# Prompt scores as three rounded products, a later weight split, and 512-column out-projection units

**Profile.** How to read it: one execution, slowest core, us unless ns; L and a number is a source line. 1 busy time by engine, 2 the same in 40 slices (tenths; PEclk the granted TensorE clock), 3 DMA queues, 4 the chain that set the end, 5 groups by cost and what they waited for, 6 DMA issues and landing times.

```text
span 2797.7 us, 58528 instructions
## 1 busy us (share of the span) xinstructions
PE 2670.9 (95%) x23168; PEld 2424.9 (87%) x23168; DVE 1819.1 (65%) x2996; ACT 1343.3 (48%) x2520; POOL 142.3 (5%) x248
## 2 busy tenths in 40 slices
PE   6999998999999999989998999999989999999998
PEld 6998898999999878889997666666989999998877
DVE  4334328888888778633104777775259888887786
ACT  5363216455454434624215777776065555454342
POOL 0000000000000120000011000000000000000210
PEclk9999999999999999999999999999999999999999
DMA  4122212222222876322456777767122222226873
GB/s 151 59 69 70 78 53 72 82 72 77 78 75 72 296 270 200 125 76 86 135 166 221 246 246 250 241 225 255 58 80 70 83 70 77 80 73 201 299 241 131
DMA packets 244836, 385.06 MB, mean 138 GB/s; under 512 B 16201, under 2 KB 144735, under 8 KB 244653
## 3 DMA queue, kind: packets, MB, share of 16 engines
q1 hardware_dynamic: 209776, 283.10, 31.4%
q0 software_dynamic: 25536, 90.69, 9.3%
q10 hardware_dynamic: 9340, 8.66, 1.0%
HBM read 309.74 MB, written 72.64 MB: 137 GB/s over the span
## 4 chain that ended last, share of the span: by engine, by line
PE 79%; DVE 6%; issue 5%; ACT 5%; DMA 4%; SPq 0%; POOL 0%; ACTq 0%; DVEq 0%; POOLq 0%
PE ps L416 20%; PE ps L417 20%; PE ps L418 20%; PE ps L1394 2%; PE ps L1314 2%; PE ps L1386 2%; PE ps L1326 2%; PE ps L1412 2%; PE ps L1358 2%; DMA wd_s<-d_two 1%; PE ps L425 1%; PE ps L426 1%; PE ps L542 1%; ACT k_t L1468 1%; DMA d_two<-wd_s 1%
## 5 line engine op out<-in xcount | busy, mean ns | idle before, releaser
L416 PE MATMUL ps<-w_hi,act_hi 128*128 128x256 f32 x1600 | 460.7, 288 | 7.1 <-issue 2.1
L418 PE MATMUL ps<-w_hi,act_lo 128*128 128x256 f32 x1600 | 454.1, 284 | 0.0
L417 PE MATMUL ps<-w_lo,act_hi 128*128 128x256 f32 x1600 | 453.6, 284 | 0.0
L416 PE MATMUL ps<-t_hi,wa_hi 128*128 128x272 f32 x1408 | 405.9, 288 | 2.4 <-DVE up_u L2119 1.3
L417 PE MATMUL ps<-t_lo,wa_hi 128*128 128x272 f32 x1408 | 405.7, 288 | 0.0
L418 PE MATMUL ps<-t_hi,wa_lo 128*128 128x272 f32 x1408 | 404.3, 287 | 0.0
L416 PEld LDWEIGHTS ps<-w_hi,act_hi 128*128 128x128 f32 x1600 | 305.4, 191 | 17.3 <-issue 10.7
L416 PE MATMUL ps<-b_hi,wa_hi 128*128 128x272 f32 x1056 | 306.7, 290 | 11.5 <-ACT b_sum L1965 7.5
L417 PEld LDWEIGHTS ps<-w_lo,act_hi 128*128 128x128 f32 x1600 | 306.3, 191 | 0.0
L417 PE MATMUL ps<-b_lo,wa_hi 128*128 128x272 f32 x1056 | 306.1, 290 | 0.0
L418 PEld LDWEIGHTS ps<-w_hi,act_lo 128*128 128x128 f32 x1600 | 305.7, 191 | 0.0
(11 more groups left out here) (365 smaller groups left out, 5377.9 us busy)
## 6 DMA issues: line engine op xcount, KB each, us to landing
pk_raw<-in_cache_sb_k_dram SPq DMA_DIRECT2D x128, 384.0 KB, 3.7
w_raw<-in_w_up_dram SPq DMA_DIRECT2D x88, 512.0 KB, 4.9
d_raw<-in_w_down_dram SPq DMA_DIRECT2D x154, 256.0 KB, 3.5
gated<-g_out POOLq DMA_DIRECT2D x44, 544.0 KB, 3.0
gt<-gated SPq DMA_DIRECT2D x44, 288.0 KB, 4.5
pv_hi<-in_cache_sb_v_dram SPq DMA_DIRECT2D x32, 384.0 KB, 4.1
pv_lo<-in_cache_sb_v_dram SPq DMA_DIRECT2D x32, 384.0 KB, 4.1
pv_raw<-in_cache_sb_v_dram SPq DMA_DIRECT2D x32, 384.0 KB, 4.6
```

What stands on the lines that cost most here:

```text
L416: pe.matmul(out, ahi, bhi, start=first, stop=False, **kw)
L417: pe.matmul(out, ahi, blo, start=False, stop=False, **kw)
L418: return pe.matmul(out, alo, bhi, start=False, stop=last, **kw)
```

**Old kernel.**

- time, median of 3 runs: 2801.46 us (2799.75 to 2801.88)
- profiled execution, its own time: 2799.39 us
- its span: 2797.7 us
- granted TensorE clock: 0.987
- TensorE matmul busy: 2670.9 us (95%)
- VectorE busy: 1819.1 us (65%)
- ScalarE busy: 1343.3 us (48%)
- chain that ended last, TensorE's share: 79%

**Reference program.**

```python
def stick_breaking(q, k, v, bias, q_pos, k_pos):
    z = jnp.einsum('bqhd,bkhd->bhqk', q, k, preferred_element_type=jnp.float32) * (SB_HEAD_DIM ** -0.5)
    z = z + bias.astype(jnp.float32)[None, :, None, None]
    mask = k_pos[None, :] < q_pos[:, None]
    log_keep = jnp.where(mask, jax.nn.log_sigmoid(-z), 0.0)
    log_after = lax.cumsum(log_keep, axis=3, reverse=True) - log_keep
    a = jnp.where(mask, jnp.exp(jax.nn.log_sigmoid(z) + log_after), 0.0)
    return jnp.einsum('bhqk,bkhd->bqhd', a.astype(v.dtype), v)

# in reference(), for each layer i (mix: token mixer, mem_out: cross-attention)
xp = xp + jnp.concatenate([mix_p, mem_out_p], axis=-1) @ w_out[i]
xs = xs + jnp.concatenate([mix_s, mem_out_s], axis=-1) @ w_out[i]
```

**Patch.** Queries and keys of a head pair are kept as rounded high halves (ScalarE's copies out of PSUM) and low halves (four new VectorE subtractions, `pair_low`, after VectorE's work on the old pair); a score chunk becomes three rounded products for each head. TensorE waits for the low halves before it reuses a PSUM bank of the pair and before the pair's first scores. The low halves lie where layer 1's first out-projection weights are split to, so that split moves from the end of the input projection to the end of the attention; its raw weights wait in their load buffer, and one page buffer moves. An out-projection unit becomes 512 output columns by half of K, still four units, each adding into the residual.

```diff
         r = Region(phase0)
-        q_t = r("q_t", [P, SEQ])
-        kk_t = r("kk_t", [P, SEQ])
+        q_hi = r("q_hi", [P, SEQ], F32R)
+        kk_hi = r("kk_hi", [P, SEQ], F32R)
...
         s_brk = [r("s_brk0", [96, 2 * P + NQ])]
         stage_at = keep + size([P, NT, MIX]) + size([P, 2, 2 * MEMW])
+        s_brk.append(r("s_brk1", [96, 2 * P + NQ]))
...
         W_OUT1 = 2 + 7 + 4 + 2 + 10
         half_at = w_hi_at + (1 - W_OUT1 % 2) * size([P, KT, UW])
-        spare = [half_at, half_at + 2 * size([P, KT, UW]), w_hi_at + 4 * size([P, KT, UW])]
-        pv_ring = [sb_at("pv_hi", [P, 2, MIX], spare[0]), sb_at("pv_lo", [P, 2, MIX], spare[1]),
-                   sb_at("pv_raw", [P, 2, MIX], spare[2]), pv_own]
+        first_at = w_hi_at + W_OUT1 % 2 * size([P, KT, UW])
+        spare = [half_at, half_at + 2 * size([P, KT, UW]), first_at + 2 * size([P, KT, UW])]
+        pv_ring = [sb_at("pv_first", [P, 2, MIX], spare[2]), sb_at("pv_hi", [P, 2, MIX], spare[0]),
+                   sb_at("pv_lo", [P, 2, MIX], spare[1]), pv_own]
+        r = Region(first_at)
+        q_lo = r("q_lo", [P, SEQ], F32R)
+        kk_lo = r("kk_lo", [P, SEQ], F32R)
+        assert r.at <= first_at + size([P, KT, UW])
...
             v = w[:, bass.ds(c0, UW)].rearrange("(k p) f -> p k f", p=P)
             load_unit(sp, n, v[:, 0:4, :], v[:, 4:8, :], w_raw[:, 0:4, :], w_raw[:, 4:8, :])
+        def load_out(sp, l, u):
+            kh, nh = u % 2, u // 2
+            v = A["w_out"][l][512 * kh:512 * kh + 512, 512 * nh:512 * nh + 512].rearrange("(k p) f -> p k f", p=P)
+            dst = w_raw[:, :, :].rearrange("p (a b) f -> p a (b f)", b=2)
+            load_unit(sp, out0[l] + u, v[:, 0:2, :], v[:, 2:4, :], dst[:, 0:2, :], dst[:, 2:4, :])
+        def wide(w, par):
+            return w[:, par].rearrange("p (a b) f -> p a (b f)", b=2)
...
             act_mem_load(act, l)
             for n in range(1, IN_U[l]):
-                split_hi(act, in0[l] + n + 1, (in0[l] + n + 1) % 2)
+                if l == 0 or n + 1 < IN_U[l]:
+                    split_hi(act, in0[l] + n + 1, (in0[l] + n + 1) % 2)
...
                 if n == 1:
                     dve_mq_norm(dve, l)
-                split_lo(dve, in0[l] + n + 1, (in0[l] + n + 1) % 2)
+                if l == 0 or n + 1 < IN_U[l]:
+                    split_lo(dve, in0[l] + n + 1, (in0[l] + n + 1) % 2)
...
         RING = ring_order()
+        PAIR_JOB = {RING["q", i, j]: 4 * i + j for i in range(NPAIR) for j in range(4)}
...
             sp.wait_ge(in_st, IN_ST)
             sp.wait_ge(w_used, out0[1])
-            sp.wait_ge(w_ok, out0[1] + 1)
...
                 if n >= RT:
                     pe.wait_ge(evac, n - RT + 1)
+                    if n - RT in PAIR_JOB:
+                        pe.wait_ge(qk_lo, PAIR_JOB[n - RT] + 1)
...
                 i, t = BU[u]
                 if u % 8 == 0 and c == 0:
-                    pe.wait_ge(evac, RING["q", i, 3] + 1)
+                    pe.wait_ge(qk_lo, 4 * i + 4)
...
                     pe.wait_ge(bp_sig, Z_BEFORE[u] + 2 * c)
                 k0, n = spans(t)[c]
-                for h in range(2):
-                    rows = slice(h * HD, (h + 1) * HD)
-                    pe.matmul(ps[:, 3 + h, 0:n], q_t[rows, t * P:(t + 1) * P], kk_t[rows, k0:k0 + n],
-                              start=True, stop=True).then_inc(bp_z, 1)
+                halves = [slice(h * HD, (h + 1) * HD) for h in range(2)]
+                for h, rows in enumerate(halves):
+                    pe.matmul(ps[:, 3 + h, 0:n], q_hi[rows, t * P:(t + 1) * P], kk_hi[rows, k0:k0 + n],
+                              start=True, stop=False, skip_group_check=True)
+                for h, rows in enumerate(halves):
+                    pe.matmul(ps[:, 3 + h, 0:n], q_hi[rows, t * P:(t + 1) * P], kk_lo[rows, k0:k0 + n],
+                              start=False, stop=False, skip_group_check=True)
+                for h, rows in enumerate(halves):
+                    pe.matmul(ps[:, 3 + h, 0:n], q_lo[rows, t * P:(t + 1) * P], kk_hi[rows, k0:k0 + n],
+                              start=False, stop=True, skip_group_check=True).then_inc(bp_z, 1)
...
             def pair_turned(i):
                 for j in range(4):
-                    dst = (q_t, kk_t)[j // 2]
+                    dst = (q_hi, kk_hi)[j // 2]
...
                 for i in pair_at(G):
                     pair_turned(i)
+                if G == NG_S - 2:
+                    split_hi(act, out0[1], out0[1] % 2)
...
             dve.wait_ge(bs_kn, 1)
             dve.memset(ps[:, 6, 0:192], 0.0).then_inc(bs_kn, 1)
+            def pair_low(i):
+                for j in range(4):
+                    lo, hi = ((q_lo, q_hi), (kk_lo, kk_hi))[j // 2]
+                    cols = slice((j % 2) * 512, (j % 2 + 1) * 512)
+                    dve.wait_ge(evac, RING["q", i, j] + 1)
+                    dve.tensor_tensor(lo[:, cols], ps[:, RING["q", i, j] % RT, :], hi[:, cols].bitcast(F32),
+                                      ALU.subtract).then_inc(qk_lo, 1)
+            pair_low(0)
...
                     for h in range(2):
                         prompt_left(u, h)
+                for i in pair_at(G):
+                    pair_low(i)
                 if G == 0:
                     dve_mem_lo(dve, 1)
+            dve.wait_ge(bs_av, 4 + NG_S - 3)
+            split_lo(dve, out0[1], out0[1] % 2)
...
             for t in range(NT):
                 pe.wait_ge(out_ev, un * 9 + (t + 1))
-                for k in range(KT):
+                for k in range(HK):
+                    q = HK * (u % 2) + k
                     if t == NPT:
-                        last = mm2(pe, ps[:, t % CB, 0:UW], act_hi[:, k, SEQ:NTOK + NS],
-                                   w_hi[:, par, k, :], w_lo[:, par, k, :], k == 0, k == KT - 1)
+                        last = mm2(pe, ps[:, t % CB, :], act_hi[:, q, SEQ:NTOK + NS],
+                                   wide(w_hi, par)[:, k, :], wide(w_lo, par)[:, k, :], k == 0, k == HK - 1)
                     else:
-                        last = mm3(pe, ps[:, t % CB, 0:UW], act_hi[:, k, tok_cols(t)], act_lo[:, k, tok_cols(t)],
-                                   w_hi[:, par, k, :], w_lo[:, par, k, :], k == 0, k == KT - 1)
+                        last = mm3(pe, ps[:, t % CB, :], act_hi[:, q, tok_cols(t)], act_lo[:, q, tok_cols(t)],
+                                   wide(w_hi, par)[:, k, :], wide(w_lo, par)[:, k, :], k == 0, k == HK - 1)
...
                 else:
                     dve.wait_ge(out_mm, un * 8 + (t + 1))
-                xs = x[0:ROWS[t], t, bass.ds(u * UW, UW)]
+                xs = x[0:ROWS[t], t, 512 * (u // 2):512 * (u // 2) + 512]
                 if t == NPT:
-                    dve.tensor_tensor(xs, xs, ps[0:NS, t % CB, 0:UW], ALU.add).then_inc(row_sum, 1)
+                    dve.tensor_tensor(xs, xs, ps[0:NS, t % CB, :], ALU.add).then_inc(row_sum, 1)
                     dve.wait_ge(row_sum, out_sum0[l] + u + 1)
-                    dve.tensor_tensor(xs, xs, ps[NS:P, t % CB, 0:UW], ALU.add).then_inc(out_ev, 1)
+                    dve.tensor_tensor(xs, xs, ps[NS:P, t % CB, :], ALU.add).then_inc(out_ev, 1)
                 else:
-                    dve.tensor_tensor(xs, xs, ps[:, t % CB, 0:UW], ALU.add).then_inc(out_ev, 1)
+                    dve.tensor_tensor(xs, xs, ps[:, t % CB, :], ALU.add).then_inc(out_ev, 1)
...
                         load_cols(sp, in0[0] + n, win[0], u * UW)
...
-                load_cols(sp, out0[l], A["w_out"][l], 0)
+                load_out(sp, l, 0)
```

More of the change, by code:

```diff
@@ L221, in build @@
         assert r.at <= spare[1] + size([P, KT, UW])
-        s_brk.append(sb_at("s_brk1", [96, 2 * P + NQ], spare[2] + size([P, 2, MIX])))
         r = Region(x_at)
@@ L350, in build @@
                                      "hi", "lo"))
-        evac, x_kept = sem("evac"), sem("x_kept")
+        evac, x_kept, qk_lo = sem("evac"), sem("x_kept"), sem("qk_lo")
         cv_ok, silu_ok, gate_ok, dn_mm, dn_ev = (sem(n) for n in ("cv_ok", "silu_ok", "gate_ok", "dn_mm", "dn_ev"))
@@ L362, in build @@
         st_ld, tl_out = sem("st_ld"), sem("tl_out")
-        bs_n, bs_edge, bs_b = sem("bs_n"), sem("bs_edge"), sem("bs_b")
+        bs_n, bs_b = sem("bs_n"), sem("bs_b")
         st_mm, st_ev, tl_ev = (sem(n) for n in ("st_mm", "st_ev", "tl_ev"))
@@ L1583, in left_of @@
                     new = s_left[:, PAGES * P:PAGES * P + NQ]
-                    dve.tensor_tensor_scan(new[:, ::-1], new[:, ::-1], query_of[0:96, ::-1], 0.0, ALU.mult, ALU.add).then_inc(bs_edge, 1)
-                    dve.wait_ge(bs_edge, G // NGR + 1)
+                    dve.tensor_tensor_scan(new[:, ::-1], new[:, ::-1], query_of[0:96, ::-1], 0.0, ALU.mult, ALU.add).then_inc(bs_scan, 1)
+                    dve.wait_ge(bs_scan, G + G // NGR + 1)
                 dve.tensor_tensor_scan(c[:, ::-1], c[:, ::-1], zero1[0:96, 0:1].broadcast_to([96, 2 * P]),
```

(4 more changed lines are left out.)

**Forecast.** TensorE, busy for 95% of the span, was taken to bound the kernel. Terms: 26 + 2 - 9 - 6 = 13 us slower, so 2813 us, range 2799 to 2830; faster 0.18, same 0.17, slower 0.65.

**Outcome.** Slower: a run takes 0.96% more time than it did.

The changed kernel took 2829.29 us (median; 2820.24 to 2832.06), the kernel before 2801.61 us in the same comparison: ratio 1.0096, 95% interval 1.0080 to 1.0111, so 27.7 us slower, at the upper edge of the stated range. Of its five executions two took 2820 to 2821 us at a mean granted clock of 0.981, three 2829 to 2832 us at 0.978 to 0.980; the trace is of one of the longer ones (2829.59 us).

The account below looks back on a forecast made before the run.

Parts of the forecast that it names:

- The waits: Layer 1's attention: at five changes of head pair, scores start 5.3 us later behind VectorE's four subtractions; 26 us added.
- The out-projection: Both layers: one 512-column matmul (0.23 us) replaces two of 256 (0.238), 384 such pairs per layer; about 6 us less.
- The products: Layer 1's prompt scores: three rounded products, heads side by side, cost 37 us instead of 46; 9 us less.
- First pair and late split of the weights: First pair's low halves and weight split at the attention's end, each a serial step; an estimated 2 us added.
- The strongest way to the other side: TensorE's later waits shrink by as much as the switches cost, only savings stay: about 2788 us; faster given 0.18.

**Why the prediction was right in its cause and too small in its size.**

The forecast was 13 us slower, the sum of 26 and 2 us added and 9 and 6 us saved; measured were 27.7 us. The cause forecast is the main one: TensorE waits at each of the five changes of head pair for four subtractions that VectorE takes up only after its work on the old pair. These waits alone came to 25.7 us, and the lower clock behind them to some 11 us more, which the forecast did not have. With the low halves filled once ahead of the loop, and the three products kept, the attention fell from 485.8 to 454.2 us and the kernel to 2798.8 us, the same as the kernel before measured beside it (ratio 0.9998). With nothing changed but VectorE's order, the subtractions ahead of the old pair's second head, it fell to 461.8 us.

- **The waits: 26 us forecast, 25.7 measured.** The five changes of pair grew from 13.9 to 39.6 us in total. The reading was right: it found the wait by laying the new VectorE work behind the instruction that VectorE is still busy with at that moment, and not where TensorE waited before the change. It had one wait ahead of the scores; the trace has two, since a bank of PSUM is also held until the first subtraction has read it.
- **What the sum lacked: the clock, some 11 us.** This is the step that failed. The forecast priced a wait at its length. Behind the two waits of a change, 3.8 to 4.5 and 1.4 us, the granted clock was 0.50, which is 1.2 GHz, and the scores and the work after them ran at half rate until it rose again. With idle matmuls in the waits the changes of pair stayed as long (39.4 us), the clock stayed at 1.00 behind them, and from the first change to the out-projection it took 401.9 us and not 413.1. The Trainium skill (TensorE: Matmul & The Clock Gate, section "What's actually happening") says that an idle TensorE is gated to 1.2 GHz and that activity releases it; the traces of the changed kernel and of the one with filled waits agree, with 0.50 behind the wait and 1.00 where it was filled.
- **The out-projection: 6 us forecast for two layers, 1.3 measured in layer 1 and none to be seen in layer 0 (105.6 and 105.7 us).** This term was over-sized too. The forecast took 0.238 us for two 256-column matmuls and 0.23 for one of 512, a difference of two rounded numbers. In the out-projection itself they are 0.237 (over twenty-four starts) and 0.232 (over ten), and at the end of a layer a wait for a residual add twice as wide gives back 0.5 us. In layer 0 the first matmuls ran at the low clock in both profiles, until 320.0 us before and until 323.2 us after, so what the wide units save there is not shown.
- **The products: 9 us forecast, about 7.7 measured.** The two heads do run side by side: six rounded matmuls of 512 columns hold TensorE for 0.89 us, not for six times 0.23. They replace float32 matmuls that held it for 1.06 us. The chunks of 256 and 384 columns save 0.08 and 0.12 us, that of 128 costs 0.06 more; six chunks of 512 and two of each other size in each of six pairs give 6 x (6 x 0.166 + 2 x (0.083 + 0.122 - 0.059)) = 7.7 us. That the forecast came near is in part luck: priced by the column alone, its chunk of 512 takes 0.69 us new and 0.86 old, both 0.20 us too little, and the two errors cancel.
- **First pair and late split of the weights: 2 us forecast, 3.1 measured.** No row stood behind these 2 us. The first pair's scores begin 1.4 us later after its transposes (5.5 against 4.1 us), and the last stretch, from the attention's last transposes of keys but one to the out-projection, grew from 13.9 to 15.6 us.

Together: from the first change of pair to the out-projection the time grew from 381.2 to 413.1 us, 31.9 us more. Waits of 25.7, the clock's 11.0 (the 11.2 less 0.2 by which the changes themselves differ), the late split's 1.7, and 6.4 saved by the products of five pairs make 32.0 us. The first pair took 3.0 us less (75.7 to 72.7), although its scores begin later: its products save 1.3 us, and a stretch at the low clock in it, ahead of any change of pair, lasted 3.4 us and not 6.8. That length is no effect of the change: with the same code up to there it was 10.2 us in the kernel with the filled waits. So the attention grew by 28.9 us, and with the 1.3 us that layer 1's out-projection saved that makes 27.6, beside 27.7 us between the medians. That the two agree so closely is chance: the profiled executions differ by 30.2 us, and the attention began between 1489.6 and 1503.8 us in the profiles of the changed kernel and its four variants, whose TensorE work before it is the same. The clock's 11 us are from the one execution of the changed kernel that was traced; the five lie between 2820 and 2832 us, and what it cost in the others is not shown.

The strongest way to the other side was that TensorE's later waits shrink by as much as the changes cost. It did not happen: its two largest waits elsewhere in the attention, for the keys that ScalarE copies in the sample attention, add up to 5.6 and 5.0 us, the same before and after. TensorE was busy for 426.6 of the 456.9 us before, so there was little to give back.

**What to carry to other kernels.**

When a producer is added to an engine, look at what that engine is doing at the moment the consumer will ask, not at how busy it is on average: VectorE was 73% busy in the attention and still 2.5 us behind when TensorE asked (its last product for the old pair ended at 1576.70, TensorE began the new scores at 1574.20). Moving the four subtractions between two heads' work, with no work saved, took 24.0 us off the attention. Price a wait of TensorE by its length and by the rate of what follows, and read the granted clock behind the wait: here 25.7 us of waits cost some 11 us more.

**What the runs showed of the hardware.**

The granted clock fell to 0.50 behind all five changes of pair with waits of 3.8 to 4.5 and 1.4 us, and, with the subtractions moved ahead, behind one of five with waits of 0.6 to 1.1 and 1.4 us. Idle matmuls into a bank that is overwritten later kept it at 1.00 there and saved 11.2 of 413.1 us. Two 64-row rounded matmuls on the two halves of the partitions run at once: the second and third product of both heads start 0.23 us apart at 512 columns (1601.91 and 1602.14), the step that one 128-row matmul takes (0.232).
